# Expert sums as four 64x64 products on the array's quarters, and six more units of the second block made early

### Which function is being tuned?

```python
def chunk_fn(hc):                                   # 128 tokens
    ...
    top_s, pos = lax.top_k(cand, PEER_TOPK)         # 16 experts for each of 8 heads
    expert_idx = jnp.take_along_axis(cand_idx, pos, axis=-1)
    gate = jax.nn.softmax(top_s, axis=-1)
    u = expert_u[expert_idx]
    act = jax.nn.gelu(jnp.einsum('thkd,td->thk', u, hc), approximate=False)
    vv = expert_v[expert_idx]
    return jnp.einsum('thk,thkd->td', (gate * act), vv)
```

### Which lines change?

The diagonal is 64 columns wide: row p holds its weight in column p mod 64, made from a folded identity `eye`. Each pick's sum becomes four matmuls instead of two. Rows 0 to 63 and rows 64 to 127 of the array take the two halves of the tokens, and each half and each 512 columns of v has its own quarter of the array; so the sums of a half lie in bank `2t + half`, its two column halves in different partitions. The finishing adds of a tile go by 64 partitions, four instead of two. `summed` counts all four streams. `EARLY` goes from 40 to 46, so the filler has no whole unit left; VectorE may take more than one low part in a group.

```diff
-EARLY = 40
+EARLY = 46
...
+HALF = P // 2
+STREAMS = ((0, 0), (1, 1), (0, 1), (1, 0))
...
-        diag, diag_offset = placed(nc, st.ctx, "peer_diag", [P, SLOTS, P])
+        _, diag_offset = placed(nc, st.ctx, "peer_diag_room", [P, SLOTS, P])
+        diag = same_place(nc, "peer_diag", [P, SLOTS, HALF], diag_offset)
+        eye = st.sb("eye", [P, HALF])
...
+        def sums_of(groups):
+            return len(STREAMS) * groups
+        def rows_of(half):
+            return slice(half * HALF, (half + 1) * HALF)
+        def sum_at(t, half, c):
+            return bank[2 * t + half][rows_of(half ^ c), :]
...
-                            nc.scalar.activation(diag[:, p % SLOTS], ident, ACT.Copy,
+                            nc.scalar.activation(diag[:, p % SLOTS], eye[:], ACT.Copy,
...
                     for c in range(2):
-                        part = x[:, t, c * 512:(c + 1) * 512]
-                        nc.vector.tensor_tensor(part, bank[2 * t + c][:], part, ALU.add).then_inc(added, 1)
+                        for half in range(2):
+                            part = x[rows_of(half), t, c * 512:(c + 1) * 512]
+                            nc.vector.tensor_tensor(part, sum_at(t, half, c), part, ALU.add).then_inc(added, 1)
...
+                nc.vector.tensor_tensor(eye[:], ident[:, 0:HALF], ident[:, HALF:P], ALU.add).then_inc(eye_ready, 1)
...
-                    if lows < LOWS_BESIDE and low_group(lows) <= g:
+                    while lows < LOWS_BESIDE and low_group(lows) <= g:
...
-                        for c in range(2):
-                            mm = nc.tensor.matmul(bank[2 * t + c][:], diag[:, p % SLOTS],
-                                                  uv[:, p % SLOTS, D + c * 512:D + (c + 1) * 512],
+                        for half, c in STREAMS:
+                            rows = rows_of(half)
+                            mm = nc.tensor.matmul(sum_at(t, half, c), diag[rows, p % SLOTS],
+                                                  uv[rows, p % SLOTS, D + c * 512:D + (c + 1) * 512],
                                                   start=(n == first_of(t) and p % TOPK == 0),
                                                   stop=(n == last_of(t) and p % TOPK == TOPK - 1))
-                    mm.then_inc(summed, 1)
+                            if p == by_tensor[-1]:
+                                mm.then_inc(summed, 1)
```

More of the change, by code:

```diff
@@ L1154 @@
                    if n == QUERIES + DT + EARLY_UNITS or low_group(n) > LAST_GROUP)
-assert all(low_group(n) < low_group(n + 1) for n in range(FIRST_LOW, LOWS_BESIDE - 1))
+assert all(low_group(n) <= low_group(n + 1) for n in range(FIRST_LOW, LOWS_BESIDE - 1))
 def merge_and_experts(nc, w, bank, cols, const, ident, subkeys, z_store, attnT, h2T, peer_uv, x, gain, gain_row, mem, mem_store,
@@ L1237, in merge_and_experts @@
         z_kept, last_act, last_dve = (st.sem(n) for n in ("z_kept", "last_act", "last_dve"))
-        vector_added = st.sem("vector_added")
+        vector_added, eye_ready = st.sem("vector_added"), st.sem("eye_ready")
         iota = const.whole("iota").rearrange("p (a b) -> p a b", a=TOPK)
@@ L1341, in _ @@
                     if n == EARLY - RING:
-                        sp.wait_ge(summed, LAST_GROUP - 1)
+                        sp.wait_ge(summed, sums_of(LAST_GROUP - 1))
                     w.load(sp, r0 + Z_UNITS + RING + n + 1)
@@ L1438, in norms @@
                     for c in range(2):
-                        act.wait_ge(added, 2 * t + c + 1)
+                        act.wait_ge(added, 4 * t + 2 * (c + 1))
                         square(0, c)
@@ L1505, in _ @@
                 act.wait_ge(warm_ready, 1)
+                act.wait_ge(eye_ready, 1)
                 nc.scalar.activation(warm[:, 1:2], warm[:, 0:1], ACT.Sqrt)
@@ L1562, in _ @@
                         if g >= RINGS:
-                            act.wait_ge(summed, g - RINGS + 1)
+                            act.wait_ge(summed, sums_of(g - RINGS + 1))
                         for p in range(GROUP * g + size * i, GROUP * g + size * (i + 1)):
@@ L1608, in _ @@
                     if g >= RINGS:
-                        pool.wait_ge(summed, g - RINGS + 1)
+                        pool.wait_ge(summed, sums_of(g - RINGS + 1))
                         if vector_picks(GROUP * (g - RINGS + 1)):
@@ L1741, in finish @@
                 def finish(t):
-                    dve.wait_ge(summed, groups_up_to(t))
+                    dve.wait_ge(summed, sums_of(groups_up_to(t)))
                     if t == TT - 1:
@@ L2185, in _ @@
                         pe.wait_ge(arrived[g % RINGS], 16 * GROUP * (g // RINGS + 1))
+                    by_tensor = [p for p in picks(g) if not by_vector(p)]
                     for p in picks(g):
```

### Where does the old version spend its time?

The page is one execution under the profiler, slowest core; times in us unless marked ns, Lnnn a source line. Parts: engine busy times, 40 slices in busy tenths (PEclk is TensorE's granted clock), DMA queues, the critical chain, the costliest instruction groups (busy, mean ns, idle before and its releaser), DMA issues. The chain is left out here.

```text
span 2427.3 us, 34942 instructions
## 1 busy us (share of the span) xinstructions
PE 2150.1 (89%) x12592; PEld 1438.8 (59%) x12592; DVE 1761.6 (73%) x3986; ACT 852.8 (35%) x1969; POOL 698.4 (29%) x574
## 2 busy tenths in 40 slices
PE   8999899998989898877777888789999998988999
PEld 6887566764444444423233333367777788877777
DVE  7999696678676767667777667789887675457663
ACT  4222665233323333232333223433333342225631
POOL 0000312353433333434343333444334100001133
PEclk9999999999999999999999999999999999999999
DMA  4333214599999999999999999999999852353152
GB/s 156 104 104 113 74 53 147 201 389 371 420 421 418 418 415 418 413 420 395 422 420 421 413 416 411 407 405 419 420 421 422 319 197 91 94 154 135 64 184 96
DMA packets 137915, 714.85 MB, mean 295 GB/s; under 512 B 14736, under 2 KB 25360, under 8 KB 71952
## 3 DMA queue, kind: packets, MB, share of 16 engines
q0 software_dynamic: 73728, 536.90, 53.5%
q1 hardware_dynamic: 64016, 175.72, 20.6%
HBM read 691.07 MB, written 21.50 MB: 294 GB/s over the span
## 5 line engine op out<-in xcount | busy, mean ns | idle before, releaser
L2193 PE MATMUL bank<-peer_uv,peer_diag 128*128 128x512 f32 x1844 | 871.0, 614 | 206.5 <-ACT peer_diag L1567 195.9
L1932 DVE SCALAR_TENSOR_TENSOR peer_uv<-peer_uv,h 128x1024 f32<-128x1024 f32 x512 | 620.6, 1223 | 345.6 <-DMA peer_uv<-in_peer_uv,peer_index 345.3
L1613 POOL DMA_INDIRECT peer_uv<-in_peer_uv,peer_index x512 | 551.8, 1078 | 855.3 <-PE bank L2193 590.0
L2193 PEld LDWEIGHTS bank<-peer_uv,peer_diag 128*128 128x128 f32 x1844 | 338.6, 194 | 647.9 <-issue 647.1
L169 PE MATMUL bank<-hT_high,weight_low 128*128 128x384 f32 (+1 forms) x952 | 345.7, 363 | 0.0
L167 PE MATMUL bank<-hT_high,weight_high 128*128 128x512 f32 (+1 forms) x744 | 322.2, 433 | 5.7 <-POOL weight_low L250 2.3
L242 POOL TENSOR_TENSOR weight_low<-weight_ring,weight_high 128x1024 fp32r<-128x1024 f32 x46 | 111.8, 2429 | 598.7 <-ACT weight_high L225 598.7
L1560 ACT ACTIVATE peer_gelu<-peer_dots 128x2 f32<-128x2 f32 (+1 forms) x257 | 52.2, 203 | 656.9 <-DVE peer_uv L1932 656.5
L168 PE MATMUL bank<-hT_low,weight_high 128*128 128x512 f32 (+1 forms) x744 | 275.0, 370 | 0.0
L225 ACT ACTIVATE weight_high<-weight_ring 128x1024 fp32r<-128x1024 f32 x145 | 153.1, 1056 | 297.4 <-PE bank L169 271.9
L1567 ACT ACTIVATE peer_diag<-const,peer_weight 128x128 f32<-128x128 f32 x461 | 162.8, 395 | 232.5 <-DVE peer_weight L1728 230.2
(11 more groups left out here) (469 smaller groups left out, 3138.5 us busy)
## 6 DMA issues: line engine op xcount, KB each, us to landing
weight_ring<-in_weights SPq DMA_DIRECT2D x224, 512.0 KB, 4.0
peer_uv<-in_peer_uv,peer_index POOLq DMA_INDIRECT x512, 12.0
z_store<-fill_stage SPq DMA_DIRECT2D x30, 256.0 KB, 2.4
z_store<-early_stage SPq DMA_DIRECT2D x40, 192.0 KB
merge_z<-z_store SPq DMA_DIRECT2D x8, 768.0 KB, 6.5
raw_query<-in_weights SPq DMA_DIRECT2D x12, 512.0 KB, 4.4
merge_z<-z_store SPq DMA_DIRECT2D x12, 512.0 KB, 4.6
raw_out<-in_weights SPq DMA_DIRECT2D x6, 512.0 KB, 6.8
```

What stands on the lines that cost most here:

```text
L1613: pool.indirect_dma_start(uv[:, p % SLOTS], None, peer_uv, bass.IndirectOffsetOnAxis(index[:, n % 2, p % TOPK:p % TOPK + 1], 0)).then_inc( ...
L1932: nc.vector.scalar_tensor_tensor(uv[:, p % SLOTS, 0:D], uv[:, p % SLOTS, 0:D], 1.0, h2[:, t], ALU.mult, ALU.mult, accum_out=dots[:, p % TO ...
L2193: mm = nc.tensor.matmul(bank[2 * t + c][:], diag[:, p % SLOTS], uv[:, p % SLOTS, D + c * 512:D + (c + 1) * 512], start=(n == first_of(t) a ...
```

### How fast was the old version?

| what | value |
|---|---|
| time, median of 3 runs | 2434.04 us (2430.67 to 2438.78) |
| span of the profiled execution | 2427.3 us |
| PE / DVE / ACT / POOL busy | 2150.1 / 1761.6 / 852.8 / 698.4 us |
| gathers (software queue) | 536.90 MB in 512 issues |
| HBM traffic over the span | 294 GB/s |
| spacing of 512-column split matmuls at the chain's end | 0.23 us |
| one early unit: load, store | 512.0 KB, 192.0 KB |

### What was predicted before the run?

Gathers were taken to bound the kernel through most of the expert stage, about 620 to 1900 us. Terms -5 + 10 - 14 = -9 us, and a little less in splits and stores, gave 2424 us, range 2398 to 2444.

### Faster or slower?

The edit hardly moved the run time (+0.21%).

The change made the kernel slightly slower: 2439.87 us as the median of 20 runs (2432.31 to 2493.29) against 2435.35 us of 20 runs of the kernel before, a ratio of 1.0021 with a 95% interval of 1.0011 to 1.0030, which is 5.1 us (2.7 to 7.3). One run of the twenty of each kernel fell in a slower state (2493.29 and 2495.15 us), and the ratio is taken without them. 2424 us was forecast.

A forecast was written before the change was run, and what follows sets the result against it.

The forecast's parts named there:

- The bytes: Expert stage, saturated part: six more early units add 4.3 MB of DMA traffic, 10 us lost at 414 GB/s.
- PE's room and six more splits of 1.2 us: Expert stage: PE has room for six more units since half its sums' time goes; VectorE gets six 1.2 us splits.
- The beginning of the expert stage: 300 to 620 us, PE 94% busy and DMA at 0.62: cheaper weighted sums win 5 us.
- The second block: Six filler units shrink from 33 to 13 us of PE; some turns into waits, so 14 us won in the attentions.
- The strongest way to the other side: Weighted sums: quarters do not overlap in float32, a pick takes 3.4 us of PE or more, some 2800 us; slower overall 0.18.
- the 1 us that I had estimated: Weighted sums: four overlapping 64x64 products take 1 us per pick instead of 1.89, some 0.9 us gained on each of 461.

### Why was the prediction wrong?

I forecast some 10 us won; 5.1 us were lost. Term by term:

**The main cause.** The expert stage became longer by more than the second block gave back. In the two traces its last weighted sum ended at 1944.5 us instead of 1925.9, 18.6 us later, and all that follows took 494.2 us instead of 501.4 us, 7.2 us less. (Their difference, 11.4 us, is larger than that of the medians, since the traced run of the kernel before was 6 us faster than its median.) It is the six units that cost: the kernel before with 46 early units and its old sums took 2444.7 us (ratio 1.0052, 1.0036 to 1.0068), and with the new sums and 40 units the kernel took 2433.8 us (1.0009, 0.9998 to 1.0020). With the old sums their cost is clear of the noise; with the new ones, 1.0021 against 1.0009, the times alone would not show it. In the last tile the DMA engines are busy without a gap (share 1.02 from 1600 to 1900 us before the change), and the six units cost there twice. First, their weights and stores are 6 x 704 KB = 4.3 MB, at 418 GB/s 10 us; with 40 units and 4.2 MB of useless loads the kernel took 9.5 us more than without the loads. Second, they come with holes in the gathers: the rate from 1600 to 1900 us fell from 418 to 404 GB/s, and 14/418 of 300 us are 10 us. The two make 20 us, against 18.6 us seen.

**The bytes** were forecast as 10 us, and that was right.

**The holes were not in the sum, and this is the step that failed first.** For the expert stage I had 10 us for the bytes less 5 us won at its beginning, so 5 us where the traces show 18.6. I counted PE's room and six more splits of 1.2 us on VectorE, by busy time, and put at nothing what an engine waits for in order. But 57 units in 50 groups put two units into each of six groups. A ring of four slots gives the weights of a unit no more than three units' time to land, a load takes about 10 us behind the gathers (issued at 1738.1 us, its high part begun at 1748.1 us; it took as long in the kernel before), and the second unit comes too early. VectorE's waits for high parts rose from 3.4 to 37 us, and in three of those groups a wait of 4.7 to 5.5 us held up the row add that frees a gather's slots: GpSimd issued the next gather after 10 to 11 us of waiting, and the rate fell to 277 to 365 GB/s. With 40 units and six artificial stalls of 5 us on VectorE at those places the kernel became 16 us slower, with the same kind of holes. That shows that such a stall costs time. How much of the change's own loss it is stays open: about 10 us by the DMA rate, as little as 1 us by the balance below, and no run had the six units without the holes. Nor does the sum of the waits decide: with the useless loads VectorE waited 43.5 us for high parts, and the rate stayed at 415 GB/s. Making the low parts behind the row adds did not remove the holes: the wait for the weights moved to ScalarE (105 us) and the rate stayed at 406 GB/s.

**The beginning of the expert stage** was forecast as 5 us won, since PE was 94% busy from 300 to 620 us with the DMA engines at 0.62, and that failed too. The first weighted sum starts only at 514 us, so that two thirds of that stretch have none to shorten. PE did become freer, and one gather more was issued by 620 us (47 against 46) and by 1500 us (383 against 382), which is 2.5 us; by 1550 us both kernels had issued 400. In the times nothing of it arrived: with the quarters and 40 units the kernel took 2433.8 us against 2431.5 us. The finishing adds by halves take 1.6 us more at the end of the stage (four in 2.85 us instead of two in 1.29); where the rest of the lead went isn't settled.

**The second block** was forecast as 14 us won. The attentions gave that: they took 81.4 us instead of 94.7 us, 13.3 us less. It is the surest reading: three traces with 46 early units show 81.4, 82.5 and 81.4 us, four with 40 show 94.7, 96.1, 95.0 and 94.7. But the block as a whole gave half, 7.2 us in the pair, because the recurrence ahead of them became longer: 294.6 to 298.6 us in the three traces and 286.5 to 292.5 us in the four. TensorE's filler there is the same (608 records, 84.4 us against 84.1); the granted clock was 0.76 against 0.85 in its last part, in the profiled pair. Whether the early units have a hand in that, or the runs merely differ, stays open.

**The balance.** By the medians, the quarters alone +2 us, the bytes +9.5 and the attentions -13.3 make -1.5 us; the measured +5 us leaves some 7 us for the holes and the longer recurrence together. If all 6 us of the recurrence belong to the change, 1 us is left for the holes.

**The strongest way to the other side** was that the quarters would not overlap in float32. They do: at the full clock a pick's eight records took 1.09 us, its four records on the whole array 1.95 us, and two picks in a row took 1.95 us against 3.67. So the 1 us that I had estimated holds at the full clock of 2.4 GHz; at the lower level of 1.2 GHz two picks took 3.69 us (at 1205.6 us, granted clock 0.50), and the mean over the stage was 1.26 us, so that a third of the sums' time went and not half. (The 3.4 us per pick that I gave this rival rest on no row; four matmuls at half of the old 1.89 us each would take 3.8 us.) The Trainium skill, "TensorEngine Tiling (Array Packing)", section "Tiling Modes", says that different tiles can load weights and multiply in parallel; the trace agrees, with a gain of 1.8 to 1.9. It didn't matter: from 620 to 900 us PE's busy time fell from 250 to 195 us and the gathers went on at 418 to 419 GB/s.

The slower time came by another way than that one: a stage that was full of bytes got more of them, and a schedule of one unit per group was pressed beyond what its ring could load.

### What carries over to other kernels?

Where the DMA engines bound a stage, cost what is moved into it by its bytes at the stage's own rate, however idle the compute engines are there. Then look at what the new work waits for in order: a load that lands late ahead of the instruction that frees gather slots can cost time that no engine's busy time shows, and moving that wait to another engine that is also in the loop did not remove it here. Freeing an engine that isn't the bound was worth nothing by itself (2433.8 us against 2431.5); beside the six units it was worth some 0.3%, less than they cost. And where work is taken out of one stage, weigh the whole block behind it and not that stage alone: the attentions gave back 13.3 us and the block 7.2.

### What did the runs show of the hardware that I had not expected?

- With less work for PE its granted clock was lower: the mean over the whole span went from 0.980 to 0.907, and from 900 to 1500 us from 0.98 to 0.82, with PE 61% busy in place of 80%. It goes with the quarters and not with the six units: from 900 to 1500 us the kernel with the quarters and 40 units had 0.82, the one with 46 units and the old sums 0.98. In places it was at its lower level of 1.2 GHz, as from 1205.7 to 1209.3 us (0.50), after PE had been idle for 4.3 us. It cost nothing there, since the gathers set the pace (414 and 415 GB/s).
- Six stalls of 5 us on an engine ahead of the gathers' release cost 16 us of the 30 us, though four groups of gathers have slots.
- A load of 512 KB behind the gathers took about 10 us to land (median of 1600 to 1900 us: 10.0 and 9.8), against medians of 4.0 and 4.4 us over the whole of the two kernels.
